# Routing rearranged, the first expert pair interleaved, and identity products in seven pauses of TensorE

### What does this kernel compute?

```python
def second_block(x, ...):            # x comes from first_block
    h = rmsnorm(x, attn_norm[l])
    ...
    x = x + jnp.einsum('bse,ed->bsd', mix, w_out[l])
    h = rmsnorm(x, ffn_norm[l]).reshape(B * S, D)
    y = hierarchical_moe(h, w_group[l], w_router[l], w_gate[l], w_up[l], w_down[l])
    x = x + y.reshape(B, S, D)
    return rmsnorm(x, final_norm)

def hierarchical_moe(h, w_group, w_router, w_gate, w_up, w_down):
    """h: (T,D). Top-1 expert group, then top-2 experts inside that group; gated-MLP experts."""
    T = h.shape[0]
    group_logits = jnp.einsum('td,dg->tg', h, w_group).astype(jnp.float32)
    group_prob = jax.nn.softmax(group_logits, axis=-1)
    g_sel = jnp.argmax(group_logits, axis=-1)
    p_group = jnp.take_along_axis(group_prob, g_sel[:, None], axis=-1)
    expert_logits = jnp.einsum('td,de->te', h, w_router).astype(jnp.float32)
    expert_logits = expert_logits.reshape(T, N_GROUPS, EXPERTS_PER_GROUP)
    in_group = jnp.take_along_axis(expert_logits, g_sel[:, None, None], axis=1)[:, 0]
    in_prob = jax.nn.softmax(in_group, axis=-1)
    top_p, top_i = lax.top_k(in_prob, EXPERT_TOPK)
    top_p = top_p / jnp.sum(top_p, axis=-1, keepdims=True)
    within = jnp.sum(jax.nn.one_hot(top_i, EXPERTS_PER_GROUP, dtype=jnp.float32) * top_p[..., None], axis=1)
    combine = (jax.nn.one_hot(g_sel, N_GROUPS, dtype=jnp.float32)[:, :, None]
               * p_group[:, :, None] * within[:, None, :]).astype(h.dtype)
    y = jnp.zeros_like(h)
    for grp in range(N_GROUPS):
        hid = (jax.nn.silu(jnp.einsum('td,edf->tef', h, w_gate[grp]))
               * jnp.einsum('td,edf->tef', h, w_up[grp])) * combine[:, grp, :, None]
        y = y + jnp.einsum('tef,efd->td', hid, w_down[grp])
    return y
```

### What does the change do?

It has three parts. The routing: the two products with the triangle are one, the counts for the number of rounds have a bank of their own (`count`) and come last, small VectorE operations are joined or moved behind the choice, and the second half of the token split is done between the two logits. The first pair: half of its `gate_up` is issued between the gathers, two of its chunks go through `ps[4]` and `ps[5]` in place of `ps[7]`, and the wait for the number of turns comes after the first group. The identity products: `keep_busy` multiplies the identity by itself into a part of a bank that is overwritten or not read, at seven places: 20, 10, 11, 5, 14, 3 and 16 times. ScalarE's side of the first pair (left out below) copies from the same banks and reads the turns after the first group.

```diff
@@ -119,7 +119,7 @@
     around([("O", 1), ("obT", 0), ("obT", 1)], held | {first_half})
     order += [("x3T", t) for t in range(KT)]
 
-    order += [None] * ((6 - len(order)) % 8) + [("rt", 0), ("rt", 1), ("cum", 0)]
+    order += [None] * ((6 - len(order)) % 8) + [("rt", 0), ("rt", 1), ("cum", 0), ("count", 0)]
     second = plan_from(order, uses)
     return {**first, **second}
 
@@ -452,7 +452,13 @@
                 return last
 
 
+            def keep_busy(o, n):
+
+                for _ in range(n):
+                    nc.tensor.matmul(o[:, 384:512], ident[:], ident[:], start=True, stop=True)
+
             pe.wait_ge(S["const_ready"], 1)
+            keep_busy(bank("xT", 0), 20)
             for m in range(TT):
                 pe.wait_ge(S["x_normed"], m + 1)
                 for t in range(KT):
@@ -603,9 +609,10 @@
                             (lambda t: pe.wait_ge(S["mix_ready"], t + 1)) if k == 0 else None)\
                     .then_inc(*full("wo", k))
 
-            def transposed(name, ready, x, scaled=None):
+            def transposed(name, ready, x, scaled=None, meanwhile=(0, 0)):
 
                 for m in range(TT):
+                    keep_busy(bank(name, 0) if m else free(name, 0), meanwhile[m])
                     pe.wait_ge(S[ready], m + 1)
                     for t in range(KT):
                         o = free(name, t) if m == 0 else bank(name, t)
@@ -617,7 +624,7 @@
                         if m == TT - 1:
                             ins.then_inc(*full(name, t))
 
-            transposed("h1T", "h1_normed", tokB)
+            transposed("h1T", "h1_normed", tokB, meanwhile=(10, 0))
             def three(o, l, r, start, stop):
 
                 nc.tensor.matmul(o, l(HI), r(HI), start=start, stop=False)
@@ -688,6 +695,7 @@
             pe.sem_inc(S["ffn_down"], 1)
             for t in range(KT):
                 pe.wait_ge(*drained("h1T", t))
+            keep_busy(ps[2], 11)
             for q in range(SLOTS):
                 ffn_up(0, q + 1)
                 ffn_down(0, q, is_first=q == 0)
@@ -702,7 +710,7 @@
             ffn_last_two_downs()
 
 
-            transposed("x2T", "x2_scale", tokA, rdiag)
+            transposed("x2T", "x2_scale", tokA, rdiag, meanwhile=(5, 14))
             o = free("gab", 0)
             for k in range(KT):
                 pe.wait_ge(*drained("x2T", k))
@@ -946,19 +954,20 @@
                     last = mixer_out(t, k)
                 last.then_inc(*full("wout", k))
             transposed("x3T", "x3_ready", tokA)
+            keep_busy(free("cum", 0), 3)
             for m in range(TT):
                 o = free("rt", m)
                 project_tok(o[:, 0:NG + NE], wr, hT, KT, m * P, (m + 1) * P,
                             (lambda k: pe.wait_ge(*drained("x3T", k))) if m == 0 else None).then_inc(*full("rt", m))
 
+            o = free("cum", 0)
+            keep_busy(o, 16)
             pe.wait_ge(S["chosen_ready"], 1)
-            o = free("cum", 0)
-            nc.tensor.matmul(o[:, 0:NE], tri[:], sel32[:, 0, :], start=True, stop=True)
-            nc.tensor.matmul(o[:, NE:2 * NE], tri[:], sel32[:, 1, :], start=True, stop=False)
-            nc.tensor.matmul(o[:, NE:2 * NE], ones[:], sel32[:, 0, :], start=False, stop=True)
-            nc.tensor.matmul(o[:, 2 * NE:3 * NE], ones[:], sel32[:, 0, :], start=True, stop=False)
-            nc.tensor.matmul(o[:, 2 * NE:3 * NE], ones[:], sel32[:, 1, :], start=False, stop=True)\
-                .then_inc(*full("cum", 0))
+            nc.tensor.matmul(o[:, 0:2 * NE], tri[:], sel32.rearrange("p m e -> p (m e)"), start=True, stop=False)
+            nc.tensor.matmul(o[:, NE:2 * NE], ones[:], sel32[:, 0, :], start=False, stop=True).then_inc(*full("cum", 0))
+            o = free("count", 0)
+            nc.tensor.matmul(o[:, 0:NE], ones[:], sel32[:, 0, :], start=True, stop=False)
+            nc.tensor.matmul(o[:, 0:NE], ones[:], sel32[:, 1, :], start=False, stop=True).then_inc(*full("count", 0))
 
             def gather(o, b, c):
 
@@ -978,25 +987,26 @@
                                             start=True, stop=True)
                 last.then_inc(S["chunk_full"], 1)
 
-            def chunk(it, j, c):
+            def chunk(it, j, c, o=None):
                 q1 = it * 2 + (j + 1)
-                pe.wait_ge(S["chunk_read"], q1 * 6 + c)
+                pe.wait_ge(S["chunk_read"], q1 * 6 + (c if o is None else 0))
                 if c == 0:
                     pe.wait_ge(S["ptok_ready"], q1 * TT + TT)
                 if c in (0, 5):
                     pe.wait_ge(S["wslot_ready"], q1 * 2 + (1 if c else 0))
+                o = ps[7] if o is None else o
                 if c < 4:
-                    gather(ps[7], (j + 1) % 2, c)
+                    gather(o, (j + 1) % 2, c)
                 else:
-                    slots_T(ps[7], (j + 1) % 2, c - 4)
-
-            def gate_up(it, i):
+                    slots_T(o, (j + 1) % 2, c - 4)
+
+            def gate_up(it, i, k0=0, k1=KT):
                 if i >= 2:
                     pe.wait_ge(S["hid_ready"], it * PAIRS + (i - 1))
                 if i % 2 == 0:
-                    pe.wait_ge(S["chunk_read"], (it * 2 + i // 2) * 6 + 4)
+                    pe.wait_ge(S["chunk_read"], (it * 2 + i // 2) * 6 + k1 // 2)
                 o = ps[i % 2]
-                for k in range(KT):
+                for k in range(k0, k1):
                     for j in range(2):
                         q = (2 * i + j) % SLOTS
                         if k % 4 == 0:
@@ -1047,35 +1057,39 @@
             pe.wait_ge(S["xts_ready"], TT)
             for c in range(4):
                 gather(ps[4 + c], 0, c)
+                if c in (1, 2):
+                    gate_up(0, 0, 2 * (c - 1), 2 * c)
             pe.wait_ge(S["weights_ready"], 1)
             for c in range(2):
                 slots_T(ps[2 + c], 0, c)
-            pe.wait_ge(S["turns_ready"], 1)
-            middle = pe.value_load(turns_[0:1, 0:1], min_val=NG - 2, max_val=NG * ROUNDS - 2)
-
             def group(it, first, is_last):
                 for i in range(first, first + PAIRS):
                     more = not (is_last and i >= first + 2)
                     old = i >= 1
                     older = i >= 2
                     j, c = i // 2, 3 * (i % 2)
-                    gate_up(it, i)
+                    if (first, i) == (0, 1):
+                        pe.wait_ge(*drained("count", 0))
+                    gate_up(it, i, 4 if (first, i) == (0, 0) else 0)
                     if more:
                         chunk(it, j, c)
                     if old:
                         hidden_T(it, i - 1)
                     if older:
                         put_back(it, i - 2, 0)
+                    apart = (first, i) == (0, 0)
                     if more:
-                        chunk(it, j, c + 1)
+                        chunk(it, j, c + 1, ps[4] if apart else None)
                     if old:
                         down(it, i - 1)
                     if older:
                         put_back(it, i - 2, 1)
                     if more:
-                        chunk(it, j, c + 2)
+                        chunk(it, j, c + 2, ps[5] if apart else None)
 
             group(0, 0, False)
+            pe.wait_ge(S["turns_ready"], 1)
+            middle = pe.value_load(turns_[0:1, 0:1], min_val=NG - 2, max_val=NG * ROUNDS - 2)
             with pe.Fori(0, middle) as it:
                 group(it, PAIRS, False)
             group(middle, PAIRS, True)
...
@@ -2060,8 +2074,6 @@
                 stt(xts[:, LO, m, :], tokA[:, m, :], rstd[:, m:m + 1], xts[:, HI, m, :].bitcast(FP32), ALU.mult,
                     ALU.subtract).then_inc(S["xts_ready"], 1)
 
-            split_tokens(0)
-
             def spread(x, n):
 
                 return x.unsqueeze(2).broadcast_to([P, TT, n])
@@ -2074,58 +2086,57 @@
                 link(V.tensor_tensor_scan(cum, keep, eq, 0.0, ALU.mult, ALU.add))
                 link(stt(out.rearrange("p m n -> p (m n)"), cum, 1.0, eq, ALU.is_equal, ALU.mult))
 
+            split_tokens(0)
             for m in range(TT):
                 dve.wait_ge(*filled("rt", m))
                 V.tensor_scalar(lg2[:, m, :], bank("rt", m)[:, 0:NG + NE], rstd[:, m:m + 1], None, ALU.mult)\
                     .then_inc(*read("rt", m))
+                if m == 0:
+                    split_tokens(1)
             for m in range(TT):
                 dve.wait_ge(*drained("rt", m))
+            link(V.tensor_reduce(top1, lg2[:, :, 0:NG], AX.X, ALU.max))
             V.tensor_reduce(ngmax, lg2[:, :, 0:NG], AX.X, ALU.max, negate=True).then_inc(S["gmax_ready"], 1)
-            link(V.tensor_reduce(top1, lg2[:, :, 0:NG], AX.X, ALU.max))
             first_max(fgs[:], lg2[:, :, 0:NG], top1, NG)
-            for m in range(TT):
-                step(V.tensor_tensor(rmul[:, m, :, :], lg2[:, m, NG:NG + NE].rearrange("p (g e) -> p g e", g=NG),
```

(50 more changed lines are left out.)

### Where does the old version spend its time?

One profiled execution on the slowest core, in us unless ns is written; L12 is line 12 of the kernel. 1 busy time (PEld: TensorE's weight loads), 2 busy tenths in 40 slices (PEclk: granted clock), 3 DMA queues, 4 the chain that ended last, 5 costly groups with the idle time before them and its releaser, 6 DMA issues.

```text
span 988.4 us, 12843 instructions
## 1 busy us (share of the span) xinstructions
PE 935.6 (95%) x4978; PEld 642.5 (65%) x4978; DVE 491.9 (50%) x1049; ACT 306.3 (31%) x581; POOL 90.6 (9%) x140
## 2 busy tenths in 40 slices
PE   5999999999997999999979999989879999999996
PEld 4774468867855999999768875755553544445432
DVE  7299999447235666555534446442231333233334
ACT  4412112423013445444251341352321222222213
POOL 3651310000000122000000001000000000000000
PEclk9999999999998999999989999999979999999999
DMA  9621534241424456544424316120428999999971
GB/s 356 267 97 74 190 151 171 96 159 44 170 86 170 171 182 249 207 172 171 170 86 152 114 76 246 54 86 1 197 115 341 422 389 412 406 412 401 401 289 62
DMA packets 22500, 197.99 MB, mean 200 GB/s; under 512 B 2753, under 2 KB 2881, under 8 KB 4657
## 3 DMA queue, kind: packets, MB, share of 16 engines
q1 hardware_dynamic: 16128, 157.45, 41.0%
q0 software_dynamic: 6000, 38.72, 10.0%
q10 hardware_dynamic: 320, 1.11, 0.3%
HBM read 196.22 MB, written 1.05 MB: 200 GB/s over the span
## 4 chain that ended last, share of the span: by engine, by line
PE 74%; DVE 18%; ACT 6%; issue 1%; DMA 1%; ACTq 0%; DVEq 0%
PE bank L443 14%; PE bank L1004 11%; PE bank L623 6%; PE bank L624 6%; PE bank L625 6%; PE bank L1028 5%; PE bank L968 4%; PE bank L451 3%; PE bank L822 3%; PE bank L1042 3%; DVE scan_region L1663 1%; PE bank L768 1%; PE bank L808 1%; DVE state_region L1643 1%; PE bank L815 1%
## 5 line engine op out<-in xcount | busy, mean ns | idle before, releaser
L443 PE MATMUL bank<-hT,weight_ring 128*128 128x256 f32 (+1 forms) x768 | 172.0, 385 | 2.0 <-ACT hT L1162 2.0
L443 PEld LDWEIGHTS bank<-hT,weight_ring 128*128 128x128 f32 x768 | 146.4, 191 | 26.6 <-issue 4.2
L623 PE MATMUL bank<-split 128*128 128x256 f32 (+1 forms) x376 | 120.7, 321 | 3.3 <-DVE split L1774 3.0
L624 PE MATMUL bank<-split 128*128 128x256 f32 (+1 forms) x376 | 120.0, 319 | 0.0
L625 PE MATMUL bank<-split 128*128 128x256 f32 (+1 forms) x376 | 119.9, 319 | 0.0
L1004 PE MATMUL bank<-weight_ring,gate_region 128*64 128x512 f32 x512 | 114.4, 599 | 0.0
L1774 DVE TENSOR_TENSOR split<-weight_ring,split 128x1024 fp32r<-128x1024 f32 x62 | 73.2, 1221 | 30.1 <-ACT split L1273 24.1
L1004 PEld LDWEIGHTS bank<-weight_ring,gate_region 128*64 128x64 f32 x512 | 35.6, 138 | 67.2 <-issue 65.3
L623 PEld LDWEIGHTS bank<-split 128*128 128x128 f32 x376 | 72.5, 193 | 8.9 <-issue 4.0
L624 PEld LDWEIGHTS bank<-split 128*128 128x128 f32 x376 | 72.5, 193 | 4.8 <-issue 0.2
L625 PEld LDWEIGHTS bank<-split 128*128 128x128 f32 x376 | 72.3, 192 | 4.8
(11 more groups left out here) (461 smaller groups left out, 1307.3 us busy)
## 6 DMA issues: line engine op xcount, KB each, us to landing
weight_ring<-in_stream SPq DMA_DIRECT2D x42, 2048.0 KB, 8.0
weight_ring<-in_experts_gu SPq DMA_DIRECT2D x64, 1024.0 KB, 8.7
state_region<-in_experts_dn POOLq DMA_DIRECT2D x32, 1024.0 KB, 7.8
tokA<-in_x ACTq DMA_DIRECT2D x2, 512.0 KB, 5.0
conv_region<-in_b_in POOLq DMA_DIRECT2D x1, 1024.0 KB, 4.6
state_region<-in_ln_g POOLq DMA_DIRECT2D x2, 512.0 KB, 6.4
state_region<-in_ln_b POOLq DMA_DIRECT2D x2, 512.0 KB, 7.5
out<-tokB SPq DMA_DIRECT2D x2, 512.0 KB, 2.7
```

The source lines that it names most:

```text
L443: last = nc.tensor.matmul(o, w[:, k, c0:c0 + P], xT[:, k, n0:n1], start=(k == 0), stop=(k == nk - 1))
L623: nc.tensor.matmul(o, l(HI), r(HI), start=start, stop=False)
L624: nc.tensor.matmul(o, l(HI), r(LO), start=False, stop=False)
```

### How long did it take before?

| what | value |
|---|---|
| time, 3 runs | 987.33 us (985.49 to 988.62) |
| profiled execution, its own time | 990.07 us |
| its span | 988.4 us |
| mean granted TensorE clock | 0.978 |
| TensorE busy with products | 935.6 us (95%) |
| VectorE busy | 491.9 us (50%) |
| ScalarE busy | 306.3 us (31%) |
| DMA | 197.99 MB, mean 200 GB/s |
| TensorE in the chain that ended last | 74% |

### What was predicted before the run?

TensorE was taken to bound the kernel where the change acts, with products behind its waits at half clock. 987.3 - 9.8 (head of the experts) - 5.9 (other half-clock stretches) + 1.5 (DMA) = 973.1 us; range 967 to 981.

### Did it help?

The edit saved 0.75% of the run time.

The changed kernel took 981.77 us (median of 5, 980.36 to 981.97) against 987.83 us (985.49 to 992.64) for the kernel before. The ratio is 0.9925, with a 95% interval of 0.9896 to 0.9953. Run again beside the experiments it took 980.19 us (6 runs, 975.29 to 982.38) against 988.02 us, a ratio of 0.9912 (0.9892 to 0.9932). It is faster by 6 to 8 us; 14.2 were forecast.

What follows compares the result with a forecast made beforehand.

Steps and rivals of the forecast that it cites:

- the gathers begin 4.3 us earlier by the routing alone: Routing: router at full clock, counts back after 0.6 us instead of 2.4, VectorE's chain 0.3 us shorter; gathers 4.3 us earlier.
- the router's product at full clock, about 3.4 us: Router: its 32 records, which took 5.56 us, were to take about 3.4 us at full clock.
- fitting their pause at 0.24 us each: At the identity products: each costs about 0.24 us, so each series fits its pause.
- From the first gather to the second pair: Head of the experts: 20.5 us become about 16 at full clock with no wait for `ps[7]`, a gain of 4.5 us.
- for the second pair: Second pair's gate and up products: 7.02 us in place of 8.00, a gain of 1.0 us.
- The three earlier places at half clock: Stretches at 305, 320 and 502 us were to give about 1.5, 1.6 and 2.8 us, 5.9 together.
- 1.5 us were taken off for the DMA: Experts, DMA share 1.00: loads move along with the products, less 1.5 us for what they don't follow.
- a median of 987.3 us: Time of the kernel before, from which the forecast took its gains to reach 973.1 us.
- For the start: Start of the kernel: nothing counted, as the twenty products fall in an earlier wait than the one before 16 us.

Runs made afterwards that it cites:

- eight between the router's steps: The changed kernel with eight identity products more, one ahead of every second step of the router's product; 978.92 us, ratio 0.9912 to the kernel before.

### Why was the prediction wrong?

The forecast was 973 us, with a range of 967 to 981; measured were 981.77 and, once more, 980.19 us. The direction was right and the gain, 6 to 8 us, about half of the 14.2 forecast.

The main cause of the outcome: the kernel gains 4 us from the rearranged routing and first pair and 4 us from the identity products. With the rearrangement alone it took 984.49 us, with the products alone 984.28 us, against 988.52 us before. It does not gain 14 because the clock still falls: at the router, where the identity products were to hold it, and in the trace at one new place. TensorE was busy in all of the ten microseconds from 710 to 720 us and still had a granted clock of 0.66 there. Of five traces with the identity products and the router's own product as it was, four fell there. Why it fell stays open.

Point by point, by the two traces, whose spans differ by 8.1 us:

- The forecast said that the gathers begin 4.3 us earlier by the routing alone. That step failed. It took the router's product at full clock, about 3.4 us, and the sixteen identity products behind it as fitting their pause at 0.24 us each. The clock fell at 712 us: the product took 4.60 us, the sixteen 6.06 us (partly at half clock), and they ended 1.9 us after VectorE's choice of the experts, which the counts behind them need. The gathers gained 1.2 us, not 4.3. With ten in place of sixteen, at 0.44 us each, the stretch from the router's end to the first gather was 1.15 us shorter.
- Even at full clock the term was too large. In an execution of a near copy (four products more, far ahead of the router) in which the clock did not fall, the router's product took 3.76 us and the sixteen 3.82, and the gathers gained 3.4 us. There the split of the tokens, whose second half the change had put between the two logits, was on the chain in place of the router's product: the second logit was read at 709.04 us, 0.3 us after TensorE had it. That execution's span was 14.6 us shorter than the one before, close to the 14.2 forecast, but partly by luck: the routing gave 0.9 us less, and the 1.5 us taken off for the DMA were not lost.
- From the first gather to the second pair 4.5 us were forecast and 4.6 measured (20.5 to 15.9 us), and for the second pair 1.0 and 1.0 (8.00 to 7.02 us). Two causes share it, as the runs with one part each show: the gathers at full clock (4.09 us for the four in place of 6.46), and no wait for the one bank between the chunks, after which the clock had fallen once more.
- The three earlier places at half clock were to give 5.9 us and gave 4.6: 0.5 at 305 us in place of 1.5, 1.7 around 320 us and 2.4 at 502 us. At 305 us only TensorE's products gained; the 1.5 us of ScalarE's copies behind them took as long as before.
- No term was there for a fall at a new place. The trace has one: from 575 to 582 us the same products as before, after the same wait of 0.9 us, ran at half clock and cost 3.3 us of the lead over the kernel before (4.62 to 1.36). That is not a fixed cost of the change: in another execution of the same kernel that stretch ran at full clock, while the stretch at half clock that both kernels' traces have at 660 to 664 us began at 656. Filling that wait with four products gave 978.51 us, but the changed kernel left as it was also reached 975.3 us, so the filling is not shown to have done it.
- 1.5 us were taken off for the DMA, and nothing was lost: the lead over the kernel before was 8.07 us at the 767th microsecond and 8.1 at the end, with TensorE busy all the time and the DMA share at 1.00 from 760 to 940 us. The first load in the experts was issued at 728.77 us in place of 735.21, so the loads moved along. In the execution with a lead of 14.6 us at 761 us it was still 14.6 at the end.
- The forecast took gains read from one execution of the kernel before, of 990.07 us at a mean clock of 0.978, off a median of 987.3 us. Most of the executions of that kernel had 0.981 to 0.983 and so less to win back. That is 2.7 us of its sum: the execution with the clock full at the router took 975.5 us, not 973.
- For the start nothing was forecast, and nothing came: the lead is -0.06 us at 303 us.

The parts of the shortfall between the two traces: 3.1 (routing) + 3.3 (new stretch) + 1.3 (smaller gains before), less 1.5 (DMA) and 0.1, is 6.1, and 14.2 - 6.1 = 8.1 us. Between the medians it is 6.1 us, as the traced execution of the kernel before was 2.2 us above its median and that of the changed kernel 0.2 us.

The Trainium skill bears on this in two places. "TensorE: Matmul & The Clock Gate", section "What's actually happening", says that the activity window is free-running and that the number of slow products varies from run to run. The traces agree: from 13 to 20 us two executions of the changed kernel had 0.76 and 0.55. More than the start-up varies here: six executions of the changed kernel lie at mean clocks from 0.987 to 0.994 and at 982.4 to 975.3 us. The same page's section "Why this matters for your kernels" advises to leave no long idle gaps between bursts. Here that was not enough: from 700 to 710 us TensorE was idle for 0.63 us in all, and the clock fell at 712.

### What carries over to other kernels?

Count what a series of products that nobody reads costs at half clock too, and size it so that it ends before the wait does: if the clock falls all the same, each takes 0.44 us in place of 0.24, and the series lies on the critical path (sixteen took 6.06 us here in place of 3.82). Where a stretch is to run at full clock, look also at the engines beside TensorE: the chain can move to them. A forecast of a gain by the clock needs a chance for each stretch, for the places where it falls differ from one execution to the next; compare medians of several executions, look at the mean clock of the others before explaining one trace, and take gains off the time of the execution that they were read from. Removing a wait (here two chunks into other banks) and shortening a chain gained without the identity products too: alone it was worth 4.0 us here, as much as all seven series.

### What did the runs show of the hardware?

The same products ran at different clocks in different executions. Windows of the trace with the identity products alone:

```profile
34.00:38.00 4.00, 3.71 (x32) 2.87 (x33) 0.00 (x0) 3.13 (x11) 3.84 (x3) 1.00 0.89 299
39.00:48.00 9.00, 9.00 (x39) 7.16 (x37) 3.16 (x6) 5.71 (x20) 7.70 (x14) 0.50 0.47 172
```

And the trace of the kernel before, in the middle one of them:

```profile
39.00:48.00 9.00, 9.00 (x47) 7.26 (x45) 4.16 (x7) 5.19 (x18) 7.69 (x14) 1.00 0.31 126
```

Nothing of the edit touches the products there, and 9.00 busy us in 9.00 did not keep the clock up. The other five traces of kernels with the same twenty products at the start have 1.00 there.

These are the stretches below full clock from 24 to 760 us of all eight traces, by windows of 2 us:

| trace | us |
|---|---|
| before | 306-310, 318-324, 500-508, 660-666, 712-730, 742-748 |
| rearrangement alone | 306-312, 502-506, 658-664, 710-726 |
| identity products alone | 38-50, 658-664, 710-718, 738-742 |
| changed kernel | 574-584, 660-666, 710-720 |
| changed kernel once more | 654-664, 710-718 |
| ten in place of sixteen | 654-664, 710-718 |
| four more at 573 us | none |
| eight between the router's steps | 716-722 |

At 306 and 502 us the two traces without identity products are at half clock and the six with them are not. That is where the products are seen to hold it. At 320 us one of the two without them stayed at full clock too, and at the router they did not hold it in four traces of five.

The spread of one kernel's times is largely its clock. Of 19 executions of the kernel before, the five at 0.976 took 992.5 to 993.0 us, one at 0.980 took 991.6, and those at 0.981 to 0.983 took 985.5 to 989.1. It was not found what decides where a fall comes: the moment, the width of the products or both.
